# The first merge-gate projection moved ahead of the softmax transposes, in a decoder layer on 8 cores

### What is the reference?

```python
xn = rmsnorm(x, norm_pre)
z = jnp.einsum('bld,dn->bln', xn, w_in)
aq, ak, av, ag, bq, bfg, bi, bg, cu, cg, mg = split_in(z)
...
scores = jnp.where(valid[None, None, :, None], scores, NEG)
lse = jax.nn.logsumexp(scores, axis=-1)
p = jnp.exp(scores - lse[..., None])
o = jnp.einsum('brnhqk,brnkhe->brnqhe', p, vv.astype(F32))
...
gates = jax.nn.sigmoid(mg.reshape(b, L, N_BRANCH, D_MODEL))
merged = (gates[:, :, 0] * (y_a @ w_br_a) + gates[:, :, 1] * (y_b @ w_br_b)
          + gates[:, :, 2] * (y_c @ w_br_c))
out = merged @ w_out
return x + rmsnorm(out, norm_post), new_kv, s_new.astype(dt), pool_new
```

### What does the change do?

The weights of `gate00` are loaded right after those of `av0`, ahead of the raw rows `x_r`. TensorE runs `gate00` after the near values and ahead of the softmax transposes, and no longer at the end of the block. ScalarE takes its four sigmoids after the copies of `v0`, into a buffer of its own, `first_gate`, which then serves as one of the two gate buffers of the merge. The turns of the weight slots are counted from `gate01`.

```diff
-    u += [(f"av{g}", cols(COL_AV + GROUP * g)) for g in (0, 2, 1)]
+    u += [("av0", cols(COL_AV)), ("gate00", cols(COL_MG + D))]
+    u += [(f"av{g}", cols(COL_AV + GROUP * g)) for g in (2, 1)]
...
-            if b2 == b:
+            if b2 == b and (kind, b2, e) != ("gate", 0, 0):
...
+        first_gate = sb("first_gate", (P, 4, NEW))
...
-            m = n - units["gate00"][0]
+            m = n - units["gate01"][0]
...
-                s = (units["gate00"][0] + c) % NR
+                s = (units["gate01"][0] + c) % NR
...
                 sample_scores(0)
                 for q in range(1, 4):
                     near_values(q)
+                light(pe, "gate00", x_new)
 
                 pe.wait_ge(p_ready, CLS + 1)
...
                 sample_u(1)
                 values(1)
                 project(1)
-                light(pe, "gate00", x_new)
...
                     banks.free(act.activation(v0[b][:, :], bank, ACT.Copy), ("av", 0, b))
+                for m in range(4):
+                    bank = banks.read(act, ("gate00", m))
+                    banks.free(act.activation(first_gate[:, m, :], bank[:, 0:NEW], ACT.Sigmoid), ("gate00", m))
                 hi_upto(act, last("av2"))
...
-                load_upto(sp, last("av0"))
+                load_upto(sp, last("gate00"))
                 steps.wait(sp, ("sc", 1, KO - 1))
                 sp.wait_ge(x0_ready, 2)
...
-                    load_upto(sp, (last("av1") + 2, last("gate00") + 2)[2 - g])
+                    load_upto(sp, (last("av1") + 2, last("gate01") + 2)[2 - g])
...
-                load_upto(sp, last("gate00") + NR + 2)
+                load_upto(sp, last("av1") + NR + 6)
...
-            sig = [sb(f"m_gate{i}", (P, 4, NEW), F32, scope) for i in range(2)]
+            sig = [first_gate, sb("m_gate1", (P, 4, NEW), F32, scope)]
...
-                    for kind, b, e in MERGE:
+                    for kind, b, e in MERGE[1:]:
```

### What did one profiled run look like?

How to read it: one execution, slowest core, us unless ns; L and a number is a source line. 1 busy time by engine, 2 the same in 40 slices (tenths; PEclk the granted TensorE clock), 3 DMA queues, 4 the chain that set the end, 5 groups by cost and what they waited for, 6 DMA issues and landing times. The chain is left out here.

```text
span 676.5 us, 11324 instructions; the slowest of 8 cores (669.5 to 676.5 us)
## 1 busy us (share of the span) xinstructions
PE 623.5 (92%) x4358; PEld 582.7 (86%) x4358; DVE 210.1 (31%) x374; ACT 165.0 (24%) x314; POOL 79.8 (12%) x38
## 2 busy tenths in 40 slices
PE   4783999999999999999999999999299999999994
PEld 4773999887999887899899999996299999999994
DVE  1399435000326000554162212132541232211214
ACT  2262323112123111112322102435841221000002
POOL 0002304102404000000000000230241400000000
PEclk9896999999999999999589998989596899888898
DMA  8974203010303000565099555487350214999800
GB/s 199 257 273 146 74 1 93 1 32 0 97 30 94 1 1 0 178 201 166 29 168 292 164 173 163 157 243 216 123 187 1 79 64 122 325 343 310 293 2 33
DMA packets 35668, 90.14 MB, mean 133 GB/s; under 512 B 5520, under 2 KB 16016, under 8 KB 35488
## 3 DMA queue, kind: packets, MB, share of 16 engines
q1 hardware_dynamic: 35616, 89.42, 43.4%
HBM read 86.07 MB, written 3.34 MB: 132 GB/s over the span
## 5 line engine op out<-in xcount | busy, mean ns | idle before, releaser
L386 PE MATMUL psum<-xf,w_raw 128*128 128x136 f32 (+1 forms) x896 | 117.1, 295 | 3.3 <-PEq L533 2.1
L386 PEld LDWEIGHTS psum<-xf,w_raw 128*128 128x128 f32 x896 | 114.3, 203 | 4.6 <-issue 4.2
L364 POOL TENSOR_TENSOR w_lo<-w_raw,w_hi 128x1024 fp32r<-128x1024 f32 x26 | 67.1, 2591 | 199.6 <-ACT w_hi L355 199.3
L435 PE MATMUL psum<-w_hi,xc 128*128 128x512 f32 x224 | 73.8, 401 | 0.0
L420 PE MATMUL psum<-xc,w_hi 128*128 128x344 f32 x336 | 62.2, 320 | 0.0
L420 PEld LDWEIGHTS psum<-xc,w_hi 128*128 128x128 f32 x336 | 54.4, 188 | 0.2
L435 PEld LDWEIGHTS psum<-w_hi,xc 128*128 128x128 f32 x224 | 42.1, 188 | 9.5
L435 PE MATMUL psum<-w_lo,xc 128*128 128x512 f32 x112 | 44.3, 395 | 0.0
L355 ACT ACTIVATE w_hi<-w_raw 128x1024 fp32r<-128x1024 f32 x32 | 33.0, 1054 | 39.8 <-PE psum L1363 17.8
L1220 PE MATMUL psum<-xc,a_q_keys 128*128 128x256 f32 (+1 forms) x192 | 39.3, 389 | 0.0
L420 PE MATMUL psum<-xc,w_lo 128*128 128x344 f32 x168 | 35.4, 318 | 0.0
(11 more groups left out here) (257 smaller groups left out, 935.5 us busy)
## 6 DMA issues: line engine op xcount, KB each, us to landing
w_raw<-in_weights SPq DMA_DIRECT2D x112, 512.0 KB, 7.0
w_raw_more<-in_weights SPq DMA_DIRECT2D x24, 512.0 KB, 15.6
s_area<-in_x_c SPq DMA_DIRECT2D x4, 1032.0 KB, 13.3
a_x_rows<-in_x_r SPq DMA_DIRECT2D x4, 1024.0 KB, 15.0
a_v_cached<-in_v_cached SPq DMA_DIRECT2D x1, 1280.0 KB, 7.5
a_k_cached<-in_k_cached SPq DMA_DIRECT2D x2, 512.0 KB, 7.8
a_mask<-in_mask_core SPq DMA_DIRECT2D x1, 720.0 KB, 5.8
y_branches<-in_x_o SPq DMA_DIRECT2D x1, 608.0 KB, 4.9
```

The costliest lines, as they stand in the source:

```text
L364: eng.tensor_tensor(w_lo[:, s, :, :], raw_of(n), w_hi[:, s, :, :].bitcast(F32), ALU.subtract).then_inc(lo_ready[who], 1)
L386: mm = pe.matmul(light_banks[name, m][:, 0:x(k).shape[-1]], raw_of(n)[:, k % 2, m * P:(m + 1) * P], x(k), start=(k == 0), stop=(k == 2 * n ...
L435: mm = pe.matmul(out, x(k)[:, part, :], w_row(w, name, k), start=(k == 0 and w is w_hi and part == 0), stop=(k == KO - 1 and part == 1))
```

### How long did it take before?

| | |
|---|---|
| times of 3 runs | 673.31 us median (672.41 to 718.5) |
| the profiled execution | 678.05 us, span 676.5 us on its slowest core (core 5) |
| spans of the 8 cores | 669.5 to 676.5 us |
| TensorE matmul busy | 623.5 us (92%) |
| VectorE, ScalarE, GpSimd busy | 210.1 (31%), 165.0 (24%), 79.8 us (12%) |
| mean DMA rate | 133 GB/s over the span; 325, 343, 310, 293 GB/s in slices 35 to 38 of 40 |
| granted TensorE clock, mean by core | 0.914 to 0.926 |

### What was predicted before the run?

The prediction took TensorE to bound the kernel. It summed 14 us later, 1 back and 1 for a restart as 673.3 + 14 = about 687.3 us, and expected 680 to 693.

### What happened to the run time?

Slower: a run takes 1.6% more time than it did.

The kernel takes 684.34 us (median of 6 runs, 682.67 to 728.98) against 672.28 us before: a ratio of 1.0162, 95% interval 1.0128 to 1.0197. It is some 11 us slower, less than the 2% line. In some executions of either kernel the cores of one die take longer at a lower granted clock (here 728.98 us, and 718.5 us of the kernel before); the ratios and intervals are of the other executions.

A forecast was written before the change was run, and what follows sets the result against it.

The forecast's parts named there:

- The banks: Gate unit ahead of the transposes: third and fourth banks held by near values; about 7.5 us runs after the softmax.
- The later rows: Raw rows queued behind 2 MB of gate weights: ScalarE's squares, and so the softmax, about 6 us later.
- The restart: TensorE restarting at a lower clock: may cost 1 to 2 us, counted as 1 in the sum.
- The block's end: Sync engine's six late weight loads stay until 571.3 us; TensorE idles there, only about 1 us comes back.
- The sum: Whole kernel: 14 us later, 1 back, 1 for the restart, added to 673.3 for about 687.3 us.
- The two delays: Ahead of the transposes: gate remainder about 7.5 us after the softmax, rows about 6 us later; transposes about 14 later.
- that leaning: Whole kernel: chance 0.56 for slower, 0.40 for within 2%, 0.04 for faster by over 2%.

### Why was the prediction right, and where its terms were off?

**The main cause.** The gate unit could not use the idle time ahead of the transposes, because two of its four PSUM banks were still held by the near values, and the reordered loads made the softmax itself later. TensorE did 8 of the gate's 64 records, waited 22.8 us for ScalarE's copy of the near values, did the other 56, and only then began the transposes: 16.7 us later by the median of the cores, counted from the last near value. What the move freed at the block's end was lost in a new wait there. With the raw rows loaded first again, and nothing else altered, the ratio to the kernel before fell from 1.0162 to 1.0088, with four free banks for the gate to 1.0101, and with both to 1.0017.

**The banks: right, the size too small.** The prediction counted the bank ring and said that the gate's third and fourth banks would come free only with the copies behind the exponentials. They did: 8 of the 64 records ran in the gap. For the rest it reckoned some 7.5 us and half a microsecond ahead of it; from the copies' start to the first transpose it was 10.15 us on the slowest core, where it had been 0.3 us. The 56 records took 9.59 us, since TensorE resumed at a granted 0.50. With four free banks, where the gate ran without a wait, all 64 took 7.58 us at 1.00. The prediction put the whole unit at 8.3 us; in the profile that it was read from, the unit took 7.98.

**The later rows: right, 6.8 us and not 6.** Two megabytes of gate weights ahead of the raw rows in the queue made them usable 6.8 us later by the median. The Trainium skill ("DMA: Bandwidth & Descriptors", Queues, rings and completion order) states that each DMA engine consumes a ring's descriptors in order; the trace fits that, as the rows, issued from 448.26 us on behind the gate's loads, were in use only at 474.43 us, after 17.4 us of waiting by ScalarE. But part of the delay arose ahead of the queue, in the sync engine's list: by the median the first load of the rows was issued 24.7 us ahead of the end of the near values, and 28.5 before the change, so 3.8 of the 6.8 us were there at the issue. That a later softmax costs its full length was shown by the kernel before with ScalarE's squares taken twice: the transposes began 8.8 us later by the median, counted from the last near value, and the kernel took 1.54% longer (0.97 to 2.11), some 10 us. The two terms, 6.8 us and the 9.9 us by which the 10.15 exceed the 0.3, make up the 16.7.

**The restart: counted on the wrong side.** The prediction added about 1 us for a restart at a lower clock. But the kernel before already paid such a restart, in its transposes: 4.35 us for 24 of them against 2.78 us after the change, where the gate unit had taken the restart on itself. A 0.9 us wait ahead of the value sums went away too. And later, in the midst of the sums, the granted clock was at 0.50 for about 10.1 us before (512.3 to 522.4 us on core 4) and for about 6.7 us after (533.3 to 540.0 us on core 6); at half the clock, the difference is worth some 1.7 us, an estimate from these two lengths. With the 1.6 us of the transposes these make up the fall of the stretch from the first transpose to the last projection's last copy, from 76.0 to 71.7 us; what set the length of the later stretch at 0.50 is not shown. The 4.3 us stood nowhere in the sum. A second restart at the merge, with its first unit at 9.17 us against 7.65, is there, but the stretch to the pooled mix grew by only 0.4 us, since TensorE waits for the pooling weights at its end on several cores in both kernels.

**The block's end: right.** The prediction said that the sync engine's six late loads would hold the block and that about 1 us would come back. The stretch from the last copy to the merge fell from 7.6 to 6.1 us, and TensorE waited 7.0 us in it. With these loads moved into the next block, on top of the rows loaded first and the four free banks, the kernel took 668.15 us, 0.9907 of the kernel before. There the stretch from the last copy to the merge takes 2.4 us, so that some 5 of the gate's 8 us at its old place do come back.

**The sum.** Forecast were 14 us later, 1 back and 1 for the restart, 14 in all and 687.3 us; measured were 16.7 later, 4.3 and 1.5 back and little else, some 10.5 us and 684.34 us. The two delays were too small by 2.7 us, the gain of 4.3 us behind the transposes was left out, and the errors partly cancel: that the time came within 3 us of the forecast is in part luck. The forecast leaned to a loss of over 2%, and it was 1.6%: that leaning missed, and the stretch from the first transpose on, where the prediction added 1 us for a restart and 4.3 us came back, is the step that it failed on.

### What carries over to other kernels?

Before moving work into an idle stretch, count its buffers through the allocator's ring up to that place: a bank whose reader comes behind the awaited event ties the moved work to that event, and the idle time stays. Look then at what its loads push back in the queue, and at which engine ends the block that the work leaves, for time freed there is only gained when that engine is done as well. And see who pays the restart after a long wait now: it moves to whatever runs first behind it.

### What was not expected of the hardware?

The same kernel showed a granted TensorE clock of 0.85 to 0.89 behind the pooled mix in one execution (86.0 to 89.0 us for that stretch, on all 8 cores) and 0.96 to 1.00 in another (78.5 to 81.3 us), with 678.05 and 671.78 us in all. A profile of before and one of after can so differ by 8 us in a stretch that the change does not touch; a stretch of equal code ahead of the change (here from 430 us, 0.92 to 0.96 against 1.00) tells whether two profiles can be compared.
